# When the sync engine issues the four held-back expert weight transfers

## The chip, the cores and the metric
One core of a Trainium2 chip runs the whole kernel in one launch. The metric is the device time of one execution in microseconds. Before the change, three runs gave 1349.64, 1350.70 and 1352.63 us (median 1350.7). The engines named here are PE (matmuls), ACT, DVE and POOL (element-wise work; POOL also issues the indirect gathers and scatters) and SP, which computes nothing and only issues DMAs, in program order, each behind the waits written ahead of it.

## The reference
`reference` runs two blocks on 512 tokens of width 1024, all in float32. The first is a transformer block: dilated window attention, a pooling branch, gates and an MLP of width 4096. The second is a mixer of three recurrences followed by a mixture of experts, and that last part is the one in question. A router picks one of 4 groups and then the 2 best of 8 experts for each token; each expert is a gated MLP with a hidden width of 256:

```
combine = einsum('nk,nke->ne', top_w, one_hot(expert_ids, 32))
for e in range(32):
    hid = silu(tok @ w_gate[e]) * (tok @ w_up[e])
    out = out + combine[:, e:e+1] * (hid @ w_down[e])
return rmsnorm(x + gate_f * out, norm_final)
```

An expert's weights are 3 MB, those of all 32 are 100 MB, and each is read once.

## The kernel before
**Stages.** The first thousand microseconds are dense matmuls in three passes (high and low parts of the operands) over a stream of 1 MB weight units. Then comes the expert part. It starts with the router: PE makes the logits of four chunks of 128 tokens (`router_logits`), DVE picks the experts, PE and DVE turn that into lists of rows (`IDXG` for gathers, `IDXS` for scatters; semaphore `idx_d`). Beside it ACT scales the normed rows of each chunk into `H2` and stores them to the tensor `h2` in HBM (L958 and L960, semaphore `hd_out`, 16 for each of four stores).

**Blocks.** The experts are worked in 32 blocks of up to 64 token slots, one an expert, and between blocks 15 and 16 of the program comes an overflow loop for experts with more tokens than that (one pass of it in this execution). For each block POOL gathers its rows from `h2` into one of three buffers `XG` (L1765, semaphores `xg_in[0..2]`). PE transposes them (`x_tr`, L2335), DVE scales and shifts them (L1532, L1534), PE multiplies by gate and up (`gate_up`, L2347), ACT and DVE form the hidden values, PE transposes these (L2354) and multiplies by down (`down`, L2365), DVE weighs the result (L1549) and POOL scatters it to the tensor `y` (L1769). PE runs gate and up of block b, then the transposes of block b+1, then down of block b-1. At the end SP reads `y` back (L663), the rows are added up and normed, and the output is stored.

**The weight ring.** The weights of an expert are three thirds of 1 MB: parts 0 and 1 are gate and up (semaphore `gu_in`), part 2 is down (`dn_in`). They lie in a ring of seven slots in SBUF. Two slots are in the area `arena`, five in `experts`. `expert_part(b, part, signal)` (L576) issues one third of the first seven experts, and before the blocks start all 21 of these are loaded one by one as their places come free of other uses. `expert_weights(b)` issues experts 7 to 31: it waits until gate and up of the block that had the slot are done (`unit_done`), issues parts 0 and 1 (L607), waits until its down is done (`m_down`), and issues part 2 (L610).

**The held-back thirds.** Slots 4 and 5 (experts 4 and 5) overlap the places of `H2` and of `XTR`, the transposed rows that the router reads. So parts 1 and 2 of expert 4 and parts 1 and 0 of expert 5 are issued last. Ahead of them SP waits for the last logits (`logits`, NC = 4), for the four stores of `H2` (`hd_out`), and, in a loop over three buffers (L640), for the first three gathers of rows into `XG`.

**What sets the order.** It is written out by hand: each engine has its own program, and semaphores tie them. All DMAs of SP go through one queue (q1), those of ACT through another (q10), POOL's gathers and scatters through a third (q0), and all of them run on the same 16 DMA engines. The first gather is issued by POOL when `hd_out` is full and `idx_d` is 1 (L1758, L1759), and has nothing to wait for from SP.

Of the kernel before, what the change touches and what calls it, by code (L numbers as in the profile page):

```python
# [82 lines left out]
def build(nc, t):  # L83

    ctx = ExitStack()
    with ctx:
# [3 lines left out]
        def sem(name):  # L90
            return ctx.enter_context(nc.semaphore(name))
# [340 lines left out]
        hd_out, xg_in = sem("h2_out"), [sem(f"x_in{x}") for x in range(3)]  # L432
# [44 lines left out]
        def copied(s):  # L477
            return sum(lev <= 6 for _, lev in ORDER[0:s + 1])

        def moved(s):  # L480
            return sum(lev > 6 for _, lev in ORDER[0:s + 1])
# [43 lines left out]
        def _(sp):  # L525
# [48 lines left out]
            def expert_part(b, part, signal):  # L574
                w = slice(UNIT * part, UNIT * part + UNIT)
                sp.dma_start(SLOTS[b][:, w], t["w_exp"][b, :, w]).then_inc(signal[b], 16)  # L576
# [59 lines left out]
            expert_part(3, 2, dn_in)  # L636
            sp.wait_ge(logits, NC)
            sp.wait_ge(hd_out, 16 * NC)
            for b in range(3):
                sp.wait_ge(xg_in[b], 16)  # L640
            expert_part(4, 1, gu_in)
            expert_part(5, 1, gu_in)
            expert_part(4, 2, dn_in)
# [981 lines left out]
        def _(pool):  # L1625
# [60 lines left out]
            for c in range(NC):  # L1686
                x1, x2, g1, g2, mean, rest, total_, _, rs = [BN[:, x, c:c + 1] for x in range(9)]
                pool.wait_ge(br_sq, 8 + 2 * c + 1)
                link(pool.tensor_scalar(mean, x2, x1, EPS, ALU.add, ALU.add))
                link(pool.tensor_scalar(rest, mean, EPS, g1, ALU.mult, ALU.add))  # L1690
                pool.wait_ge(br_sq, 8 + 2 * c + 2)
                link(pool.tensor_scalar(total_, g2, rest, None, ALU.add))
                pool.tensor_tensor(rs, total_, COLS[:, 60:61], ALU.pow).then_inc(br_rs, 1)
# [957 lines left out]
```

## Time and profile before

| | us |
|---|---|
| median of three runs | 1350.7 |
| profiled execution | 1351.19 |
| its span | 1349.3 |
| PE busy | 1279.7 (95%) |
| DVE busy | 647.9 |
| ACT busy | 385.9 |
| POOL busy | 278.3 |
| DMA, mean over the span | 188 GB/s |

The span is the time from the first to the last instruction of the profiled execution; 1.9 us of the execution lie around it. A busy PE is not a PE at its peak, since matmuls overlap and their ends are modelled. The mean of the DMA says little: the rate is about 100 to 200 GB/s during the dense part and above 400 GB/s during the experts. Queue q1, SP's, moved 227.98 of the 253.41 MB.

### The profile page before, as it was taken

How to read it: one execution, taken by the hardware profiler on the slowest of the kernel's cores; microseconds unless marked ns; L12 is line 12 of the kernel's file. 1: busy time of each engine (PE TensorE's matmuls, PEld its weight loads, DVE VectorE, ACT ScalarE, POOL GpSimd, SP SyncE). 2: the span in 40 equal slices, each digit the busy share in tenths (PEclk: the TensorE clock that was granted, in tenths of full speed). 3: DMA queues.
4: the chain of work that ended last, by engine and by line, in shares of the span. 5: the costliest groups of instructions: out<-in, count | busy, mean ns of one | idle time of the engine just before them, and what ended most of it. 6: DMA issues, size and time to landing. Idle time of an engine off the chain costs nothing.

```text
span 1349.3 us, 17678 instructions
## 1 busy us (share of the span) xinstructions
PE 1279.7 (95%) x7343; PEld 981.5 (73%) x7343; DVE 647.9 (48%) x788; ACT 385.9 (29%) x504; POOL 278.3 (21%) x258
## 2 busy tenths in 40 slices
PE   5999999999999999999999999999989879979986
PEld 5888878877878888888887888777867745544442
DVE  3322634356466365464576622237763436434434
ACT  4222445543242132231325332223221400000003
POOL 1420000002022031130212000263342023223313
PEclk9999999999999999999999999999999979989998
DMA  6522332443425345254352222224015879999995
GB/s 251 192 94 93 110 133 102 154 174 125 156 81 210 147 183 223 93 212 161 125 206 85 84 95 103 88 69 141 2 44 206 348 288 414 416 416 417 416 417 237
DMA packets 45427, 253.41 MB, mean 188 GB/s; under 512 B 9056, under 2 KB 9712, under 8 KB 18220
## 3 DMA queue, kind: packets, MB, share of 16 engines
q1 hardware_dynamic: 36380, 227.98, 44.5%
q0 software_dynamic: 7024, 17.07, 3.4%
q10 hardware_dynamic: 1952, 7.34, 1.4%
q8 instruction: 54, 0.88, 0.3%
q14 instruction: 17, 0.14, 0.0%
HBM read 240.55 MB, written 20.99 MB: 194 GB/s over the span
## 4 chain that ended last, share of the span: by engine, by line
PE 80%; DMA 7%; DVE 5%; issue 3%; ACT 2%; POOL 1%; SPq 1%; POOLq 0%; DVEq 0%; ACTq 0%
PE ps L355 21%; PE ps L357 21%; PE ps L356 21%; PE ps L2347 5%; DMA experts<-in_w_exp 4%; PE ps L2365 2%; PE ps L2182 1%; DVE experts L1351 1%; DMA arena<-y 1%; PE ps L2335 1%; DMA arena<-h,arena 1%; DMA y<-arena 1%; PE ps L1891 1%; DMA ident<-in_ident 1%; SPq L607 0%
## 5 line engine op out<-in xcount | busy, mean ns | idle before, releaser
L340 DVE TENSOR_TENSOR w_low<-raw,w_high 128x2048 fp32r<-128x2048 f32 x81 | 214.4, 2647 | 263.5 <-ACT w_high L336 263.5
L355 PE MATMUL ps<-u_high,w_high 128*128 128x512 f32 (+1 forms) x712 | 278.9, 392 | 2.1 <-DVE u_low L323 2.1
L356 PE MATMUL ps<-u_low,w_high 128*128 128x512 f32 (+1 forms) x712 | 277.2, 389 | 0.0
L357 PE MATMUL ps<-u_high,w_low 128*128 128x512 f32 (+1 forms) x712 | 277.2, 389 | 0.0
L336 ACT ACTIVATE w_high<-raw 128x2048 fp32r<-128x2048 f32 x81 | 154.7, 1910 | 160.4 <-PE ps L357 131.6
L355 PEld LDWEIGHTS ps<-u_high,w_high 128*128 128x128 f32 (+1 forms) x712 | 132.9, 187 | 33.0 <-issue 4.3
L357 PEld LDWEIGHTS ps<-u_high,w_low 128*128 128x128 f32 (+1 forms) x712 | 132.9, 187 | 28.6
L356 PEld LDWEIGHTS ps<-u_low,w_high 128*128 128x128 f32 (+1 forms) x712 | 132.9, 187 | 28.4 <-issue 0.2
L355 PE MATMUL ps<-w_high,v_high 128*128 128x512 f32 x320 | 125.3, 392 | 2.8 <-POOL v_low L1729 2.8
L356 PE MATMUL ps<-w_low,v_high 128*128 128x512 f32 x320 | 124.5, 389 | 0.0
L357 PE MATMUL ps<-w_high,v_low 128*128 128x512 f32 x320 | 124.5, 389 | 0.0
L1683 POOL TENSOR_TENSOR v_low<-arena,v_high 128x1024 fp32r<-128x1024 f32 x16 | 54.1, 3380 | 260.5 <-ACT v_high L808 260.5
L2347 PE MATMUL ps<-experts,arena 128*64 128x256 f32 x704 | 80.8, 382 | 7.7 <-DMA experts<-in_w_exp 6.7
L355 PE MATMUL ps<-w_high,u_high 128*128 128x512 f32 (+1 forms) x192 | 72.3, 376 | 1.3 <-DVE u_low L1133 1.2
L2347 PEld LDWEIGHTS ps<-experts,arena 128*64 128x64 f32 x704 | 50.3, 137 | 31.7 <-issue 7.4
L982 ACT ACTIVATE arena<-ps 128x128 f32<-128x128 f32 x32 | 8.9, 278 | 223.7 <-PE ps L2347 223.7
L357 PE MATMUL ps<-w_high,u_low 128*128 128x512 f32 (+1 forms) x192 | 71.7, 373 | 0.0
L356 PE MATMUL ps<-w_low,u_high 128*128 128x512 f32 (+1 forms) x192 | 71.6, 373 | 0.0
L355 PEld LDWEIGHTS ps<-w_high,v_high 128*128 128x128 f32 x320 | 60.1, 188 | 15.8 <-issue 3.5
L357 PEld LDWEIGHTS ps<-w_high,v_low 128*128 128x128 f32 x320 | 60.1, 188 | 12.5
L356 PEld LDWEIGHTS ps<-w_low,v_high 128*128 128x128 f32 x320 | 60.1, 188 | 12.2
L1539 DVE TENSOR_TENSOR arena<-arena,ps 128x128 f32<-128x128 f32 x32 | 9.2, 288 | 110.3 <-ACT arena L982 110.3
(403 smaller groups left out, 1726.2 us busy)
## 6 DMA issues: line engine op xcount, KB each, us to landing
raw<-in_w SPq DMA_DIRECT2D x82, 1024.0 KB, 5.0
experts<-in_w_exp SPq DMA_DIRECT2D x69, 1024.0 KB, 23.7
arena<-in_w_exp SPq DMA_DIRECT2D x30, 1024.0 KB, 22.7
arena<-in_w_ada SPq DMA_DIRECT2D x24, 1024.0 KB, 4.9
y<-experts ACTq DMA_DIRECT2D x4, 1024.0 KB, 4.3
gates<-arena POOLq DMA_DIRECT2D x16, 256.0 KB, 2.3
arena<-gates POOLq DMA_DIRECT2D x2, 2048.0 KB, 9.6
arena<-y SPq DMA_DIRECT2D x4, 1024.0 KB, 7.9
```

The costliest lines, as they stand in the source:

```text
L336: act.activation(WH[:, 1 - s, :], RAW[:, 1 - s, :], ACT.Copy).then_inc(hi_ready, 1)
L340: dve.tensor_tensor(WL[:, 1 - s, :], RAW[:, 1 - s, :], WH[:, 1 - s, :].bitcast(F32), ALU.subtract).then_inc(lo_ready, 1)
L355: pe.matmul(out, a[0], b[0], start=start, stop=False)
L356: pe.matmul(out, a[0], b[1], start=False, stop=False)
L357: return pe.matmul(out, a[1], b[0], start=False, stop=stop)
L1351: dve.copy_predicated(dst, own, src).then_inc(lvl_a, 1)
L1683: pool.tensor_tensor(VL[:, 2 * s:2 * s + 2, :], SQ[:, s % 2, :, :], VH[:, 2 * s:2 * s + 2, :].bitcast(F32), ALU.subtract).then_inc(hid_lo, 1)
L1891: last = pe.matmul(PS[64 * hh:64 * hh + 64, 4 + pair % 2, P * c:P * c + P], VT[:, kc, 64 * hd:64 * hd + 64], PTB[:, n % 2, x, :], start=(b ...
L2182: last = pe.matmul(out[:, hh, P * c:P * c + P], k_[r, P * c:P * c + P], q_[r, P * c:P * c + P], start=True, stop=True)
L2335: last = pe.transpose(PS[:, 2 + x, P * c:P * c + P], XG[:, buf, P * c:P * c + P], IDN[:, :])
L2347: last = pe.matmul(PS[BLOCK * g:BLOCK * g + BLOCK, bank, 0:256], XT[:, x, P * c + BLOCK * h:P * c + BLOCK * h + BLOCK], SLOTS[slot][:, HAL ...
L2365: last = pe.matmul(PS[BLOCK * g:BLOCK * g + BLOCK, 5 + x, :], HT[:, x, BLOCK * k:BLOCK * k + BLOCK], SLOTS[slot][:, w:w + HALF], start=k = ...
```

## The change
Before the four held-back thirds SP no longer waits for the first three gathers. The waits for the logits and for the stores of the rows stay, and so does the order of everything that SP issues.

```diff
             sp.wait_ge(logits, NC)
             sp.wait_ge(hd_out, 16 * NC)
-            for b in range(3):
-                sp.wait_ge(xg_in[b], 16)
             expert_part(4, 1, gu_in)
             expert_part(5, 1, gu_in)
             expert_part(4, 2, dn_in)
             expert_part(5, 0, gu_in)
```

## Rows read from the trace of the kernel before
**Rows 1.** The page, the span in 40 slices: GB/s that the DMA engines moved
```profile
GB/s 251 192 94 93 110 133 102 154 174 125 156 81 210 147 183 223 93 212 161 125 206 85 84 95 103 88 69 141 2 44 206 348 288 414 416 416 417 416 417 237
```
**Rows 2.** Windows: stretch, its us, busy us (instructions) by engine, clock, DMA share, GB/s
```profile
1083.00:1084.00 1.00, 1.00 (x24) 1.00 (x24) 0.87 (x4) 0.00 (x0) 0.00 (x0) 0.50 0.02 8
...
1093.50:1094.00 0.50, 0.50 (x6) 0.31 (x4) 0.00 (x0) 0.00 (x0) 0.00 (x0) 0.50 0.87 348
1094.50:1095.00 0.50, 0.50 (x8) 0.34 (x6) 0.00 (x0) 0.00 (x0) 0.00 (x0) 1.00 1.12 467
1095.00:1098.00 3.00, 2.53 (x21) 1.34 (x17) 0.99 (x3) 0.28 (x1) 0.03 (x1) 1.00 1.02 419
...
1311.00:1314.00 3.00, 1.45 (x11) 0.60 (x9) 1.45 (x3) 0.00 (x0) 0.60 (x1) 1.00 1.00 419
```
**Rows 3.** The chain of waits from 1085 us: start, us, what
```profile
1091.62 5.02 PE ps L2347 x32
...
1284.51 28.83 DMA experts<-in_w_exp
```
**Rows 4.** PE in order of time: start, us, instructions, [idle before <- what ended it]
```profile
1072.42 2.35 PE L2287 MATMUL ps<-arena,experts 128*128 128x36 f32 x16 [1.17 <-ACT experts L971]
...
1280.52 3.67 PE L2347 MATMUL ps<-experts,arena 128*64 128x256 f32 x32 [2.08 <-DMA experts<-in_w_exp]
1288.99 5.29 PE L2347 MATMUL ps<-arena 128*64 128x256 f32 x32 [2.08 <-DMA arena<-in_w_exp]
1297.54 3.67 PE L2347 MATMUL ps<-arena 128*64 128x256 f32 x32 [0.55 <-DMA arena<-in_w_exp]
1305.55 3.67 PE L2347 MATMUL ps<-experts,arena 128*64 128x256 f32 x32 [1.62 <-DMA experts<-in_w_exp]
1313.48 3.67 PE L2347 MATMUL ps<-experts,arena 128*64 128x256 f32 x32 [1.55 <-DMA experts<-in_w_exp]
```
**Rows 5.** Waits of SP's queue, 1040 to 1260 us: total, times, longest
```profile
SPq L640 <- DMA arena<-h,arena: 20.6, 2, 19.3
```
**Rows 6.** SP's issues in order of time, 1091 to 1112 us
```profile
1091.46 2.05 SPq L576 DMA_DIRECT2D experts<-in_w_exp  x4
1096.66 1.14 SPq L607 DMA_DIRECT2D arena<-in_w_exp  x2
1105.13 0.33 SPq L610 DMA_DIRECT2D arena<-in_w_exp  x1
...
1111.45 0.33 SPq L610 DMA_DIRECT2D arena<-in_w_exp  x1
```
**Rows 7.** The last store of normed rows, issued at 1074.99 us: its time to landing
```profile
DMA to landing us min/median/max: 8.8/8.8/8.8
```
**Rows 8.** Gathers 1 and 5; landings of gathers 1, 4, 5, then of all 34
```profile
1085.97 1.21 POOL L1765 DMA_INDIRECT arena<-h,arena  x1 [13.76 <-issue]
...
1097.97 1.00 POOL L1765 DMA_INDIRECT arena<-h,arena  x1 [6.16 <-PE ps L2335]
...
DMA to landing us min/median/max: 2.9/2.9/2.9
...
DMA to landing us min/median/max: 5.6/5.6/5.6
...
DMA to landing us min/median/max: 6.6/6.6/6.6
...
DMA to landing us min/median/max: 2.6/7.2/9.2
```
**Rows 9.** Landings of thirds: held first; second and third; fourth; that of 1106.0
```profile
DMA to landing us min/median/max: 5.2/5.2/5.2
...
DMA to landing us min/median/max: 8.7/9.8/10.8
...
DMA to landing us min/median/max: 12.9/12.9/12.9
...
DMA to landing us min/median/max: 12.8/12.8/12.8
```

## The prediction
> **What bounds the kernel now.** I read the page's slices first. From the 34th slice to the 39th, the experts, the DMA engines move 414 to 417 GB/s, twice the mean; the 33rd, in which the experts start, has 288 [rows 1]. PE is at 95% over the span. Two candidates, then: the weight stream and PE. The windows settle how complete the stream is: from 1095 to 1314 us the DMA share is 1.00 or a little more in each stretch of 3 us (0.98 to 1.04 in 73 of them; the first and the last stand there), at 419 GB/s; at 1083 it is 0.02, with slots still waiting for their weights [rows 2]. The chain of waits says the same from the other side: its last part holds a piece of 28.83 us of weight transfers under way, from 1284.5 to 1313.3 [rows 3]; it ends in gate and up of block 30, and behind that hang the down part of block 29, its scatter and the reading back of the rows. PE's own rows show that it waits for weights before each of its last six blocks, 1.55 us before block 30, so the stream still decides when that one starts [rows 4]. The conclusion the rest rests on: after about 1105 us the end follows the stream. A stream that becomes continuous x us later ends x us later, whatever PE does, as long as PE is not late by more than it waits now. PE's reserve up to block 30 is the sum of its waits for weights, 2.08 + 2.08 + 0.55 + 1.62 + 1.55 = 7.88 us [rows 4].
>
> **What is removed.** Two things hold the four thirds back now: the stores of the normed rows (hd_out) and three gathers (xg_in). The waits of the issuing queue show 20.6 us put down to gathers, and the issue comes at 1091.46 [rows 5, 6], the moment the third gather is in. With that wait gone, the last row store decides: issued at 1074.99 and 8.8 us on its way, it lands at 1083.8 [rows 7]. The logits wait is over by then: their matmuls end at about 1074.8 [rows 4]. So the four issues begin at about 1083.9 instead of 1091.5, 7.6 us earlier, into engines that are idle (share 0.02) [rows 2]. No work is added or removed, 4 MB each way. All that SP issues behind them (experts 7 and up) has its own waits on released slots.
>
> Were the kernel only short of stream time, one would book 7.6 us here. Two things take it away.
>
> **First, the first gather.** POOL starts it at 1085.97, held by its indices and not by SP, and it lands after 2.9 us, in idle engines; PE starts block 0's transposes on that landing, at 1088.9 [rows 3, 8]. With the change it meets the weights, issued two us before it. The nearest row of a gather beside the stream that doesn't follow a scatter is the one at 1097.97: 6.6 us. All 34 gathers have minimum 2.6, median 7.2, maximum 9.2 [rows 8]. I take 6.6, so block 0 starts 3.7 us later, at about 1092.6. The ends: no more than now (0 us) and 9.2 (6.3 us later). The Trainium skill, page "DMA: Bandwidth & Descriptors", section "Queues, rings and completion order", says that each engine takes turns between its queue rows, a packet from each. By that rule the gather can't be stuck behind all four thirds; the trace agrees, the 6.6 us being much shorter than the 12.9 us of the last held third. Had it to queue behind all of them, the gather would land near 1098 and block 0 would be some 9 us late; I give that no chance of its own.
>
> The second and third gather have cover: block 1 needs its rows only after block 0's gate and up, about 1100.3, and they would be in by about 1094.5. Nothing else runs on PE until block 0, so the 3.7 us go into every block and every release of a slot. Gate and up of block 0 ran at a low clock for its first half (granted 0.50 at 1093.5, 1.00 at 1094.5 [rows 2]; it took 5.02 us [rows 3] against 3.67 of a block at the full clock [rows 4]). PE's idle stretch ahead of it gets longer. If the clock comes back at the same distance from the start of this work, nothing is added; if it stays low all through, 32 matmuls cost another 2.2 us (of its 5.02 us some 2.7 were at the lower level and did 1.35 us worth of work; the other 2.3 would take twice as long, 7.2 to 7.3 in all). I take 0.
>
> **Second, the stream runs dry.** The four thirds started at 1083.9 are in by 14.25 us after the first issue, as now (1092.8 + 12.9 = 1105.7, from 1091.46) [rows 9]: at about 1098. Nothing can follow: expert 7's gate and up wait for block 0 to leave its slot, 1096.66 + 3.7 = 1100.4, and its down part and expert 8's gate and up wait for 1105.13 + 3.7 = 1108.8 [rows 6]. The two thirds of 1100.4 take about 9 us to land, so at 1108.8 the engines are empty or all but empty once more. From there on the queue stays ahead of the engines: PE releases a block's 3 MB every 6.32 us (1105.13 to 1111.45 [rows 6]), and they need 7.5 us at 419 GB/s [rows 2].
>
> So the offset of the continuous stream is read at the third third of that group. Now: issued at 1105.96, landed 12.8 later, 1118.8, or 13.7 us after the group's first issue, because older thirds are still in front [rows 9]. In empty engines the third of a group lands 11.6 us after its first issue (of the held four: 5.2, 9.1, 11.6 and 14.25) [rows 9]. So 2.1 us of queueing is spared, and the stream's offset is 3.7 − 2.1 = **+1.6 us**. An end for this: with the slow first packets left out (5.2 us and 2.5 for each of the others) the third lands at 10.3, and the sum is +0.3.
>
> **Sum.** The end follows the stream: +1.6 us. PE's lateness of 3.7 is 2.1 more than the stream's, and that much of its reserve of 7.88 us is used up; the last waits stay. Overflow block, scatters, final sums move as a whole. The profiled execution took 1351.19 us, 0.5 above the median of 1350.7; 1351.19 + 1.6 = 1352.8 for it, and on the median's scale 1352.3. A measurement tells about 0.2% or 2.7 us from no change.
>
> **Rivals.**
> 1. The gather hardly suffers: it slips in between the first weights, which are slow to come up to rate. For it: the gather of 1090.81, issued just before the stream begins, takes only 5.6 us. Against: this one comes 2 us after the weights' issue, and the 30 behind that of 1090.81 take 6.6 and more [rows 8]. With a delay of 0 to 1.5 us the stream's offset is −2.1 to −0.6: 1348.6 to 1350.1. By this case alone it can't reach −2.7.
> 2. The gather pays like the later ones, 7.7 to 9.2 us, since it meets a queue with all four thirds in it: PE 4.8 to 6.3 us late, sum +2.7 to +4.2, 1353.4 to 1354.9. This is the slower side, and it decides from a gather of 7.7 us on. For it: half of all gathers are at 7.2 or above, and the largest is 9.2. Against: most of them follow a scatter or another gather in the same queue, and the one that doesn't is at 6.6 [rows 8]. The low clock through all of block 0 (+2.2 with a gather of 6.6, sum +3.8) would come out the same way and is counted here.
> 3. The issue doesn't come earlier, since in most executions the row stores land late: 0, 1350.7.
> 4. The end is worth the whole 7.6 us (the weights of the last experts were short by it): 1343. It would need slots that are free before PE leaves them, and the releases [rows 6] speak against it.
>
> **Chances.** Forecast (offset +0.3 to +2.6) 0.50; rival 2 0.28; rival 1 0.13; rival 3 0.07; rival 4 0.02. Faster by over 0.2%: rival 4 and scatter of rival 1, 0.08. Slower by over 0.2%: rival 2 and the top of the forecast's scatter, 0.30. Within: 0.62. The range runs from rival 1's end to rival 2's: 1348.6 to 1354.9. The span is 1349.3 of the 1351.19 us; the 1.9 around it stay.
>
> **What would show it.** The four issues at about 1083.9. The first gather 6 to 7 us instead of 2.9, and PE's first transposes at 1092 to 1093. A gap in the DMA share at about 1098 to 1101, another shorter one near 1108, none behind. Issues of expert 7 on at +3.7 us, last gate and up at +1.6, with a wait for weights still before it. The forecast is wrong if block 0 starts within 1 us of now, or if PE's last blocks wait for nothing (then PE is the bound and the offset is PE's), or if the DMA share drops again after 1115.

## The result, and the profile after

Fifteen runs of each kernel: before 1351.11 us (median), after 1353.86; the ratio is 1.0023, with a 95% interval of 1.0015 to 1.003. That is 3.1 us slower, between 2.0 and 4.1. It lies inside the forecast range and on the side of the forecast, but it is about twice its +1.6, outside the +0.3 to +2.6 that the forecast's own case spanned and among the +2.7 to +4.2 of rival 2. In per cent it is 0.23, with an interval of 0.15 to 0.30, so it lies about at the 0.2% that were called the bound of what can be told from no change (slower than that had a chance of 0.30). The profiled execution took 1353.48 us with a span of 1351.6.

One difference between the two executions has to be taken out before times are compared. In the profile after, the work up to the router ran 0.41 us earlier: the first gather is issued at 1085.56, and at 1085.97 before [rows 8]. Below, "from the first gather" means time since its issue. Over the 14 profiles of this document that issue lies anywhere between 1085.47 and 1087.98, with no order by kernel, so a raw time of one profile against another's can be off by as much.

SP's issues after, in order of time, answer to [rows 6]:

```profile
1083.20 1.97 SPq L576 DMA_DIRECT2D experts<-in_w_exp  x4
1100.78 0.80 SPq L607 DMA_DIRECT2D arena<-in_w_exp  x2
1109.26 0.33 SPq L610 DMA_DIRECT2D arena<-in_w_exp  x1
1109.63 0.91 SPq L607 DMA_DIRECT2D arena<-in_w_exp  x2
1115.58 0.33 SPq L610 DMA_DIRECT2D arena<-in_w_exp  x1
```

The four thirds go out 8.3 us earlier, and everything behind them goes out 4.1 us later. These later issues are *releases*: SP issues them when PE has left a slot. The chain of waits (start, us, what) shows why they are late, and answers to [rows 3]. First the gather before, then the kernel after:

```profile
1085.97 2.92 DMA arena<-h,arena
```

```profile
1085.56 6.87 DMA arena<-h,arena
...
1092.48 1.13 PE ps L2333 x4
...
1093.70 0.70 DVE arena L1530
...
1094.42 0.70 DVE arena L1532
...
1095.17 5.60 PE ps L2345 x32
```

The first gather takes 6.87 us instead of 2.92, and gate and up of block 0 take 5.60 instead of 5.02. The windows after (us, busy us by engine, clock, DMA share, GB/s) show both, and what the stream does:

```profile
1083.00:1084.00 1.00, 1.00 (x24) 1.00 (x22) 0.59 (x3) 0.00 (x0) 0.00 (x0) 0.50 0.00 0
...
1086.00:1087.00 1.00, 0.00 (x0) 0.00 (x0) 0.19 (x1) 0.00 (x0) 0.77 (x1) 0.50 0.99 418
...
1095.00:1096.00 1.00, 0.83 (x4) 0.54 (x6) 0.12 (x1) 0.00 (x0) 0.36 (x1) 0.50 0.38 156
...
1098.00:1099.00 1.00, 1.00 (x6) 0.50 (x6) 0.00 (x0) 0.00 (x0) 0.00 (x0) 0.50 0.00 0
1100.00:1101.00 1.00, 1.00 (x11) 0.54 (x8) 0.00 (x0) 0.21 (x1) 0.00 (x0) 1.00 0.00 0
1106.00:1107.00 1.00, 1.00 (x11) 0.54 (x8) 0.00 (x0) 0.19 (x1) 0.00 (x0) 1.00 0.99 414
1107.00:1108.00 1.00, 1.00 (x8) 0.45 (x8) 0.84 (x3) 0.09 (x1) 0.00 (x0) 1.00 0.47 185
1108.00:1109.00 1.00, 1.00 (x6) 0.14 (x2) 0.96 (x2) 0.00 (x0) 0.00 (x0) 1.00 0.00 0
...
1311.00:1314.00 3.00, 3.00 (x20) 1.19 (x16) 1.80 (x4) 0.28 (x1) 0.00 (x0) 1.00 1.01 412
```

Read the last two columns. The gather is on its way while the engines are full (0.99 at 1086). Then they run dry twice, which means that no weights are queued for them: from about 1096 to 1101 (what still moves at 1095 and 1096 is the end of the thirds and small transfers), and from 1107.5 to 1110. Before, there was no such gap behind 1095 [rows 2]. Behind the second gap the share stays at 1.00 to the end.

Gate and up of PE's last blocks after, answering to [rows 4] (start, us, [idle before <- what ended it]):

```profile
1281.67 3.67 PE L2345 MATMUL ps<-experts,arena 128*64 128x256 f32 x32 [1.56 <-DMA experts<-in_w_exp]
1290.29 5.29 PE L2345 MATMUL ps<-arena 128*64 128x256 f32 x32 [2.22 <-DMA arena<-in_w_exp]
1300.09 3.67 PE L2345 MATMUL ps<-arena 128*64 128x256 f32 x32 [1.79 <-DMA arena<-in_w_exp]
1308.11 3.67 PE L2345 MATMUL ps<-experts,arena 128*64 128x256 f32 x32 [1.64 <-DMA experts<-in_w_exp]
1315.86 3.67 PE L2345 MATMUL ps<-experts,arena 128*64 128x256 f32 x32 [1.36 <-DMA experts<-in_w_exp]
```

Each still waits for weights, so the stream still sets the end. Block 30 starts at 1315.86 against 1313.48, 2.38 later, and the span is 2.3 longer.

**A measure that carries the rest.** I added up the GB/s of one-microsecond windows from 2.5 us before the first gather, and read off when a given number of MB had moved, from the first gather. The difference to the kernel before is the *offset of the stream*: below zero the weights are ahead of the kernel before, above zero they are behind it. For the kernel after it is:

```
MB moved         3      6      8     10     20     30     45
offset, us   -7.35  -0.64  +2.77  +2.80  +2.71  +2.67  +2.71
```

The 7.4 us that the early issue won are gone after 6 MB, 2.7 more are lost by 8 MB, and from there on the number doesn't move. The whole effect on the stream is made between 1083 and 1111.

### The profile page after: what moved, and what is told of

Same layout as the page of the kernel before. It is cut to its first block, busy times and chain, and to the rows that moved or that the text cites. A ratio compares the mean times of both kernels' runs of the same rounds, so it can differ in the third digit from the quotient of the medians.

```text
span 1351.6 us, 17677 instructions
## 1 busy us (share of the span) xinstructions
PE 1278.3 (95%) x7343; PEld 982.1 (73%) x7343; DVE 647.9 (48%) x788; ACT 385.8 (29%) x504; POOL 278.4 (21%) x258
## 4 chain that ended last, share of the span: by engine, by line
PE 81%; DMA 8%; DVE 5%; issue 2%; POOL 1%; ACT 1%; SPq 0%; POOLq 0%; DVEq 0%; ACTq 0%
PE ps L355 21%; PE ps L357 21%; PE ps L356 21%; PE ps L2345 6%; DMA experts<-in_w_exp 4%; PE ps L2363 2%; PE ps L2180 1%; DMA arena<-h,arena 1%; DVE experts L1349 1%; PE ps L2333 1%; DMA arena<-y 1%; DMA y<-arena 1%; PE ps L1889 1%; DMA ident<-in_ident 1%; PE ps L1876 0%
```

## The experiments

All ratios are to the kernel before, run on the same chip beside it. Line numbers in a fence are those of its own kernel.

### Only the first gather is waited for

```diff
-            for b in range(3):
-                sp.wait_ge(xg_in[b], 16)
+            sp.wait_ge(xg_in[0], 16)
```

> The kernel before with the wait for the first gather kept and those for the second and third taken away: the four thirds go out at about 1088.9 instead of 1091.5, when gather 1 has landed. Theory A (a late first gather makes every slot release late, and from the second release on the end follows the stream): block 0 starts where it does before, releases are unchanged, the stream loses the 1.8 us of bytes that were queued ahead of the issue of 1105.1, so the bytes run 1.5 to 2 us ahead of before to the end: ratio 0.9985 to 0.999. Rival B (the end follows PE, the stream has slack): PE unchanged, 1.000. Rival C (what costs is that the stream runs dry, not the late gather): a dry spell shows here too and the time is above 1.000.

Measured: 0.9993 (0.9984 to 1.0002). Since that interval holds both no gain and theory A's, it was run again, with the kernel after beside it.

> The same kernel as the one with the thirds behind the first gather alone, once more, since its first interval (0.9984 to 1.0002) held both no gain and the 1.5 us that theory A gives. Theory A: 0.9985 to 0.999 again and the bytes ahead of before by 1 to 2.5 us to the end. Rival B (the end follows PE): 1.000.

> The changed kernel once more beside it, for a second profile. Theory A: the first gather again takes 6.6 to 7.5 us, gate and up of block 0 5.2 to 5.7, the stream runs dry twice, at about 1096 to 1101 and 1107.5 to 1110, and then trails before by 2.3 to 3.3 us to the end: ratio 1.002 to 1.003.

Measured: 0.9998 (0.9989 to 1.0007), and 1.0022 (1.0013 to 1.0032) for the kernel after again. The loss repeats, while its second profile shows more of it than was expected (gate and up of block 0 in 6.32 us, offset +3.7). The chain of waits of the second profile of the first-gather kernel:

```profile
1085.78 2.96 DMA arena<-h,arena
...
1088.79 1.13 PE ps L2334 x4
...
1091.48 6.65 PE ps L2346 x32
```

The gather is back at 2.96 us (2.91 in the first profile) with the thirds right behind it, so the weights in flight, and not something else about the early issue, cost it its 4 us. The third gather of this profile shows the same from the other side. It was issued at 1088.60, 0.2 us ahead of the thirds, and took 6.4 us instead of 2.6:

```profile
DMA to landing us min/median/max: 6.4/6.4/6.4
```

But no gain is shown by the times, since both intervals hold 1.000, and the means are below the 1.5 to 2 us that theory A asked for. The rows tell why: gate and up of block 0 took 6.65 us here and 5.43 in the first profile, against 5.02 before. The windows of the second profile show what that does:

```profile
1106.00:1107.00 1.00, 1.00 (x7) 0.34 (x5) 0.79 (x2) 0.00 (x0) 0.00 (x0) 1.00 0.43 180
1107.00:1108.00 1.00, 1.00 (x12) 0.67 (x10) 0.58 (x2) 0.00 (x0) 0.00 (x0) 1.00 0.60 106
```

The release of the first slot is late and the stream is dry for some 2 us. The stream is 2.3 to 2.4 us ahead at 3 MB in both profiles, and only 1.4 and 0.1 us ahead at 10 MB. My expectation had counted on releases as in the profile before, and that part of it failed. Rival C (a dry spell shows here too) was right about the spell, but a time above 1.000 was not seen.

### TensorE kept busy until block 0

```diff
+            def stay_warm(count):
+                for _ in range(count):
+                    pe.matmul(PS[:, 6, 0:256], IDN[:, :], X[:, 0, 0:256], start=True, stop=True)
+
+            stay_warm(14)
             x_static(0)
+            stay_warm(3)
             for b in range(N_EXP):
```

These matmuls write to a place in PSUM that nothing reads; they are there so that PE doesn't idle. In the kernel after, first with 14 and 3:

> The changed kernel with 14 matmuls of 128x256 that compute nothing needed ahead of block 0's transposes and 3 more behind them, so that TensorE doesn't idle while the first gather is on its way. Theory A: the clock is at 2.4 GHz when gate and up of block 0 start, which then take 3.7 instead of 5.6 us; the stream is dry at that time, so the release 1.9 us earlier is worth the same at the end: about 0.4 us over before, ratio 1.000 to 1.001. Rival C (the first gather's lateness alone is the cost and the clock has no part): as the changed kernel, 1.0023. If the added matmuls themselves outlast the gather, it is slower than the changed kernel by what they outlast it.

Measured: 1.0004 (0.9995 to 1.0013). The chain of waits:

```profile
1086.12 8.69 PE ps L2406 x28
1094.82 0.45 PE ps L2333 x4
...
1096.83 3.70 PE ps L2345 x32
```

Gate and up take 3.70 us, as wanted, but the added matmuls outlast the gather, so the release was won back only in part and the stream's offset is still +2.4 in this profile. The measured ratio is smaller than that. In this profile the reading back of `y` was short as well: 8.85 us in the chain, against 12.43 in that of the kernel after, and I can't explain that. So it was tried again with 8 in front.

> The changed kernel with 8 added matmuls ahead of block 0's transposes instead of 14 (those took 8.7 us and outlasted the gather by 2.3) and 3 behind them. Theory A: the transposes begin when the first gather lands, gate and up of block 0 take 3.7 instead of 5.6 us, so releases and the dry stream come 1.9 us earlier than in the changed kernel, and the end with them: ratio 1.000 to 1.001 against 1.0023. If the clock had no part: 1.0023.

Measured: 1.0012 (1.0003 to 1.0021). The chain of waits:

```profile
1087.72 7.36 DMA arena<-h,arena
...
1095.12 0.67 PE ps L2333 x4
...
1097.36 3.70 PE ps L2345 x32
```

Now the gather decides when block 0 starts, and it takes 7.36 us. With the clock's part out of the way the offset is +0.8 instead of +2.7. The ratio falls from 1.0023 to 1.0012 and is still above one; that the rest is the gather's is read from the offset. The two intervals overlap, so this fall alone (1.5 us, give or take 1.6) isn't clear of the noise; that of the kernel with 14 and 3 (2.6 us, give or take 1.6) is. The reading back of `y` was short here too (10.36 us), and it takes 12.3 to 12.6 us in all the other 12 profiles. So the times of these two kernels may hold a gain that isn't the clock's, and what the clock costs is better read from the releases and offsets.

In the kernel before, with 5 and 3:

> The kernel before with 5 such matmuls ahead of block 0's transposes and 3 behind them. Theory A: gate and up of block 0 take 3.7 instead of 5.0 us and every release comes 1.3 us earlier, but thirds are queued at the engines already when it does, so the stream and the end stay: ratio 0.9997 to 1.0003. Rival B (the end follows PE): 1.3 us faster, 0.999.

Measured: 1.0001 (0.9992 to 1.0010), gate and up 3.70 us, release 0.7 us earlier (the 5 matmuls outlast the gather by 1.3), offset −0.2, which is about where the stream's own start lies. This and the run with 8 and 3 are the decisive pair. An earlier release is worth nothing where thirds are still queued (0.7 us earlier, ratio 1.0001), and its full length where the stream is dry (1.9 us earlier, offset 2.0 us less).

### Both together

> The thirds behind the first gather alone, and the 5 and 3 added matmuls. Theory A: the stream starts 2.5 us earlier than before, and the releases 1.3 us earlier keep it from running dry at 1105, so both count: 2.5 us faster than before, ratio 0.998 to 0.9985, and 0.5 to 0.9 us better than the thirds behind the first gather alone. Rival B (the end follows PE): 1.3 us faster, 0.999.

Measured: 0.9983 (0.9973 to 0.9993). With 3 in front instead of 5, so that they end about when the gather lands:

> The thirds behind the first gather alone, with 3 added matmuls ahead of block 0's transposes and 3 behind them, so that they end before the gather lands (5 outlasted it). Theory A: block 0's transposes at their old time, its gate and up in 3.7 us, releases 1.3 us earlier, stream 2.5 us earlier: ratio 0.998 to 0.9985. If the 3 don't bring the clock back before gate and up, as the thirds behind the first gather alone: 0.999.

Measured: 0.9981 (0.9972 to 0.9989), 2.6 us faster than before. PE in order of time:

```profile
1085.82 2.93 PE L2407 MATMUL ps<-x,ident 128*128 128x256 f32 x6
1088.55 0.65 PE L2334 MATMUL ps<-ident,arena 128*128 128x128 f32 x4
1089.03 1.46 PE L2407 MATMUL ps<-x,ident 128*128 128x256 f32 x6
1090.77 3.67 PE L2346 MATMUL ps<-arena 128*64 128x256 f32 x32 [0.28 <-DVE arena L1533]
```

Next, one third ahead of the gathers and three behind the first of them:

```diff
+            expert_part(4, 1, gu_in)
             sp.wait_ge(xg_in[0], 16)
-            expert_part(4, 1, gu_in)
```

> The 3 and 3 added matmuls, one of the four thirds ahead of every gather and three behind the first gather. Theory A: one third is moved before the gather's packets come at about 1087.8, so the gather keeps its 2.9 us or loses at most 1, and block 0 starts as before; the stream is then 1 MB ahead, but dry again when the slots are released, so little is added to what the three behind the first gather gave: 2.5 to 2.9 us faster than before, ratio 0.9979 to 0.9983. Rival E (any weights issued ahead of the first gather hold it up by the 4 us, since it waits for a turn behind what the engines have taken up): block 0 3 to 4 us late, 0.9995 to 1.001.

Measured: 0.9985 (0.9976 to 0.9994). The chain of waits:

```profile
1085.82 3.48 DMA arena<-h,arena
...
1091.58 3.70 PE ps L2346 x32
```

One third, issued 1.75 us ahead of the first gather, costs it 0.5 us and not 4, so rival E is out. In this profile the third's bytes move between 1085.0 and 1088.5, and a gather in idle engines moves its own 1.5 to 2.5 us after its issue (1087.5 to 1088.5 in the kernel before), here at about 1087.3 to 1088.3. So the two met only towards the end of the third. Together with the third gather of the run above, which was issued ahead of the thirds and slowed all the same, this speaks for what is still in transfer when the gather's own packets come, and against the order of issue. It isn't separated from the mere number of thirds. The offset is −3.0, the best of all, but the time isn't measurably better than the 0.9981 of the kernel without the early third, and lies just short of what was expected.

### Less data, ahead of the dry spell and behind it

A third of which only 16 columns are loaded (so the output lacks these weights): part 0 of expert 5, one of the held four, and in the third kernel part 2 of expert 20.

```diff
-            expert_part(5, 0, gu_in)
+            expert_part(5, 0, gu_in, 16)
```

In the kernel after:

> The changed kernel with one of the four held thirds (expert 5, part 0) cut to its first 16 columns, so that 1 MB less is moved in front; the output then lacks these weights. Theory A (behind the early thirds the stream runs dry until the slots are released): nothing is won by less data in front of a dry spell, the time is that of the changed kernel, ratio 1.0015 to 1.003. Rival D (the end follows the bytes moved since the thirds went out, early or late): 2.5 us faster than the changed kernel, 1.0004.

Measured: 1.0033 (1.0021 to 1.0045). Nothing is won; rival D is out. Its first gather took 7.43 us, though only three whole thirds were ahead of it.

In the kernel before:

> The same third cut to 16 columns in the kernel before. Theory A: here the thirds are still queued when the release of 1105.1 comes, by 1.8 us in bytes, so this much of the 2.5 us is won and the rest lost in a short dry spell: ratio 0.9983 to 0.999. Rival B (the end follows PE): 1.000.

Measured: 0.9988 (0.9979 to 0.9996). Of the 2.5 us that 1 MB needs, 1.6 are won (0.5 to 2.8); the profile's offset says 1.6 too.

In the kernel after, behind the dry spells:

> The changed kernel with part 2 of expert 20 cut to 16 columns: 1 MB less far behind the dry spells. Theory A (from 1111 on the end follows the stream): 2.5 us faster than the changed kernel, about as the kernel before, ratio 0.9998 to 1.001. Rival B (the end follows PE's lateness of block 0): nothing won, 1.0023.

Measured: 1.0001 (0.9992 to 1.0010). Against 1.0023 that is 3.0 us, give or take 1.6, so all of the 2.5 us within the noise. So from the second dry spell on the end follows the bytes, and not PE, which is as late as in the kernel after.

### One line through all of them

For each profile: the first gather's time, gate and up of block 0, the issue of expert 7's part 2 (SP's first at L610 or, in the kernel with the late third cut, L611; the release that ends the last dry spell) from the first gather's issue, that release against before's 19.16, and the stream's offset at 10 MB. For the two kernels that lack a third before this point, 2.5 us (1.05 MB at 419 GB/s) are taken off the offset. A dash: PE didn't wait for the gather, so the chain doesn't have it.

```
kernel                     gather  block 0  release  later by  offset  ratio
before                      2.92    5.02    19.16      0        0      1
after                       6.87    5.60    23.70    +4.54    +2.8     1.0023
after, again                7.13    6.32    24.68    +5.52    +3.7     1.0022
after, late third cut       7.48    5.3     24.01    +4.85    +3.0     1.0001
after, held third cut       7.43    5.3     23.92    +4.76    +2.9     1.0033
after, 14 and 3 matmuls      -      3.70    23.33    +4.17    +2.4     1.0004
after, 8 and 3 matmuls      7.36    3.70    21.83    +2.67    +0.8     1.0012
first gather only           2.91    5.43    19.57    +0.41    -1.4     0.9993
first gather only, again    2.96    6.65    20.85    +1.69    -0.1     0.9998
before, held third cut      2.95    5.3     19.47    +0.31    -1.6     0.9988
one early, 3 and 3          3.48    3.70    17.95    -1.21    -3.0     0.9985
first gather, 5 and 3        -      3.70    19.30    +0.14    -1.1     0.9983
first gather, 3 and 3        -      3.70    17.49    -1.67    -2.1     0.9981
before, 5 and 3 matmuls      -      3.70    18.46    -0.70    -0.2     1.0001
```

In ten of the thirteen lines under the first the offset is the release's lateness less 1.7 to 1.9 us. The last two are the cases in which the releases are so early that the stream hardly runs dry: there the offset is close to where the stream starts (−2.1 against −2.3 at 3 MB, and −0.2). One line, the first gather with 5 and 3, fits neither quite (−1.7 would be due). So one rule holds for the rest: the stream is as late as its start or as the second release less 1.8, whichever is later.

The 1.8 can be checked by an estimate. In the kernel before, the engines had moved 5.06 MB from 1091.5 to the release at 1105.13 (371 GB/s over 13.63 us). Six thirds are 6.29 MB, so at least 1.23 MB or 2.9 us of weights were still queued, and somewhat more, since gathers are among the 5.06. A release doesn't fill the engines at once: in the kernel after, the one of 1109.26 had moved 0.48 MB by 1112.0 (176 GB/s over 2.74 us), worth 1.15 us at the full rate, so 1.6 us went by in starting up. That leaves some 1.3 us or more. So the 1.8 is what was queued at that release before, less what a stream needs to start again.

## Why the prediction was right in its mechanism and low in its size

**What bounds the kernel.** Right. The offset is constant from 8 MB on, PE's last blocks still wait for weights, and a late third cut wins its 2.5 us while PE stays as late as before.

**The issue at 1083.9.** Right: 1083.20 and 1083.75 in the two profiles of the kernel after.

**The first gather, 6.6 us.** The mechanism is right; the size was a little low. It is 6.87, 7.13, 7.48 and 7.36 us in profiles with all four thirds ahead of it and 7.43 with three, so 4.0 to 4.6 us later and not 3.7. I had picked the nearest row with no scatter ahead (6.6); the median of all 34 would have been closer.

**The clock in block 0, taken as nothing.** This is the term that was wrong in kind. I asked whether the clock would come back later than in the profile before because PE idles longer, and answered no. As far as eight profiles can tell, that answer holds: with the short idle stretch the 32 matmuls took 5.02, 5.30, 5.43 and 6.65 us (mean 5.6), with the long one 5.26, 5.31, 5.60 and 6.32 (mean 5.6). But the cost of the low clock isn't a fixed thing, and the one profile that I had showed its smallest value. The kernel before doesn't care, because up to 1.8 us of lateness are hidden there; one profile of it can't show that. The kernel after has spent that cover, so it pays all of it: 0.58 us over the profile before in one execution and 1.30 in the other. Adding matmuls shows it from both sides: nothing in the kernel before, a release 1.9 us earlier and an offset 2.0 us smaller in the kernel after.

**The queueing spared, 2.1 us.** Nearly right, 1.8, and in part by luck. I read it off the landing of one third. In the kernel after, that third landed 10.3 us after its group's first issue (9.5 + 0.8) and not 11.6. Read my way, 13.7 − 10.3 = 3.4 us would have been spared and the sum would have been near the low end, while the bytes behind that third were later than its landing said. Bytes moved, window by window, are the steadier measure of how far a stream is: the offset of one profile varies by no more than 0.15 us from 8 to 45 MB.

**The sum.** In place of 3.7 + 0 − 2.1 = 1.6 stand 3.95 + 0.58 − 1.83 = 2.7 for the profiled execution and 4.21 + 1.30 − 1.83 = 3.7 for the other. The measured 3.1 (2.0 to 4.1) lies between. The 1.83 is itself the first profile's lateness less its offset (4.54 − 2.71), so the first sum only splits up what that profile shows; that the same 1.8 fits the other nine lines is what tests it.

**The dry spells.** Right in place, both longer than forecast since the thirds landed sooner.

**The rivals.** Rival 2 had the right time for the wrong main reason. Slower by the gather alone (7.7 us and more) didn't happen: no first gather reached 7.7. What I had counted under it as an afterthought, the clock, makes up the difference: without it the two sums are 2.1 and 2.4 us, below the 2.7 that are 0.2%. Rivals 1, 3 and 4 are out by rows: the gather isn't spared, the issue is early, and the 7.6 us vanish by 8 MB.

**Not settled.** Why the time of the 14-and-3 kernel is 1.8 us better than its own profile's stream offset, and why the reading back of `y` was short in its profile and in that of the 8-and-3 kernel; and why the 5-and-3 kernel has an offset 0.6 us worse than the rule and a time that fits the rule.

## What to carry to other kernels

A wait that seems to guard nothing may keep a queue empty for one small transfer: before you take it away, look for the latency-bound DMA that runs in that gap, and price it by a row in which the same DMA runs beside the stream. A transfer issued earlier wins nothing when the next one waits for a release; the gain is at most what is queued at that release, less the time that the stream needs to start again. And when cover is taken away, costs that it hid appear at their full and varying size, so price them by their range over executions, and not by the one profile in which they were hidden.

The better change is the smaller one: wait for the one gather that PE starts on, and keep TensorE busy until then (0.9981, 0.9972 to 0.9989).

## What the runs showed of the hardware that was not expected

An indirect gather of 2.9 us became 6.9 to 7.5 us when 3 or 4 MB of weights had gone out 1.5 to 2.4 us ahead of it, and only 3.5 us when a single third went out 1.75 us ahead. In those five profiles a shorter lead of the weights went with a longer gather: 7.48, 7.43, 7.36, 7.13 and 6.87 us at leads of 1.54, 1.65, 2.14, 2.18 and 2.36 us. So the gather landed 9.0 to 9.5 us after the first third's issue each time. What sets that time isn't shown.

The moment at which TensorE's clock comes back varies between executions of the same work: with the clock granted at 0.50 at its start in each of them, gate and up of block 0 took 5.02, 5.26, 5.30, 5.31, 5.43, 5.60, 6.32 and 6.65 us, and 3.70, with the clock granted at 1.00, where PE was kept busy ahead of it. The Trainium skill, page "TensorE: Matmul & The Clock Gate", section "Part 1: The HAM clock gate (the "warmup" mystery)", says that this point differs from run to run for one and the same kernel, at the kernel's start; the rows agree, in the middle of one.
